# A two-block transformer on one core: full-height output products in the recurrent heads, and selected attention's masks on ScalarE

## The chip, the core and the metric

The kernel runs on one core of a Trainium2 chip. The metric is device time in microseconds of one execution, launch to end. The time given for a kernel is the median of several executions; a profile is one further execution, with the hardware profiler on. The engines are TensorE (PE: matrix products; PEld is its weight load), VectorE (DVE), ScalarE (ACT), GpSimd (POOL) and SyncE (SP, which issues the weight loads). Each runs its own queue of instructions in order, and they wait for each other by semaphores.

## The reference, cut to what matters

Input is one sequence of 512 tokens and width 1024. A first block has two layers (attention with forget gates, then sliding-window attention with sinks). The second block is the one that the change touches. Of its input projection three mixers work side by side, and their outputs go through one output product, followed by an MLP.

- Recurrent heads (4 heads, width 128): with gates f, queries q, keys k and values v, state S_t = diag(f_t) S_(t-1) + k_t v_t, output o_t = S_t q_t.
- Selected attention (4 heads, width 64): an indexer scores all earlier tokens for each query, the best 128 are kept, and a softmax runs over these alone.
- A causal depthwise convolution of 31 taps over 256 channels.

```python
o_inter = einsum(q * exp(G), S)                      # what came in with the state
A[i, j] = sum_k q[i, k] * exp(G[i, k] - G[j, k]) * k[j, k]   (j <= i, within a chunk)
o = o_inter + A @ v                                  # attention part within the chunk
_, sel = top_k(score, 128)                           # selected attention: only sel takes part
```

## The kernel before, in words

All matrix products with weights are made of three 128x512 products per tile (high part times high, low times high, high times low; lines 1069 to 1071), each unit being 8 tiles. ScalarE makes the high part of a unit of weights (`split_hi`, L2273), POOL (L633) or VectorE the low part, and SP loads the next unit once that is done. Every engine's order of work is written out by hand in its own block (`block.tensor`, `block.scalar`, `block.vector`, POOL's); there is no planner. TensorE's block holds the order that sets most of the time: between the tiles of weight products (`gemm_i`, `gemm_h`, `output_m`, `fill`) stand the small products of the mixers.

**Selected attention.** VectorE finds the best 128 scores of each query block q = 1, 2, 3 (widths 256, 384 and 512) in 16 rounds of `max` (L3143) and `match_replace` (L3144), which puts -HUGE in place of the eight largest. Then one `tensor_scalar` (L3147) turns the row into a mask in place: 0 where the value is -HUGE, NEG elsewhere. In between (`between`) VectorE does other pieces: index scores (`accumulate`), taking up transposed values (`take_sv`), and the attention logits `logits_c(k)` (L1315) of six turns k, which add the mask to TensorE's scores. The turns use query blocks 1, 2, 1, 2, 3, 3, so that `logits_c(0)` needs mask 1, `logits_c(1)` mask 2 and `logits_c(4)` mask 3. Per turn, TensorE makes the scores (`scores_c`, L1303), VectorE the logits, ScalarE the exponentials (`exps_c`, L1327), TensorE transposes them (`turn_c`, L1338), ScalarE takes the result (`take_turned_c`, L1347), and TensorE mixes the values (`mix_c`, L1355). `scores_c(k)` waits for the logits of turn k-1, since they share a bank.

**Convolution.** ScalarE forms terms (`terms`, L2493), POOL adds them (L671). There are three buffers, so that ScalarE waits when POOL is three terms behind.

**Recurrent heads.** The 512 tokens are 4 chunks of 128 (`NQ`), and each chunk has two halves of 64. The attention part within a half is built in seven rounds: TensorE's `product(t, p)` (L1893), VectorE's `raise_both` (L3174) and `joined` (L3185), which puts the product's entries of one level into `aT`, held as 128 partitions (keys of both halves) x 4 chunks x 64 (queries of the half). `product(t, 7)` (L1889) is the block between the early half's keys and the late half's queries; ScalarE's `take_first` (L2617) copies it to `a0`, that lies right behind `aT`. The output is summed in one bank O by `outputs(t)`:

- per chunk, a product over the 64 early keys, with the queries of both halves (L1926; `early_rows` reads `aT` and `a0` as one row of 128);
- per chunk but the first, the state times the raised queries (L1931), which waits for VectorE's states (L3194, `states_of`);
- per chunk, a product over the 64 late keys with the late queries (L1934).

A window of head t opens (`opened(t)`) with head t-1's last steps: turn the keys (`turn_ke`, L1900; ScalarE's `take_ke`, L2612), `updates` (L1917), `outputs`, then head t's `product(t,0)`, which needs VectorE's `raise_q(t)` (L3166). ScalarE's order within a window ends with `keys` and `factor` for the next head and `take_first`. After `outputs` follow the norm (`square_h`, `sum_h`, `root_h`), the gate, and the high and low part for the output product. In window 2 VectorE also scales the convolution's result (`conv_scaled`, L3268 and L3270).

Of the kernel before, what the change touches and what calls it, by code (L numbers as in the profile page):

```python
# [20 lines left out]
P = 128  # L21
KT = D // P
NQ = SEQ // P
# [6 lines left out]
NEG = -1e30  # L30
# [98 lines left out]

AFTER.update({"end_spread": ("a_sum0", 8), "end_root": ("a_root0", 8), "end_rows": ("a_sum1", 8), "b_fine": ("a_fine", 14)})  # L130
AFTER.update({"bk_log": ("c_softplus", 1), "bk_exp": ("c_logsig", 1), "bk_mean": ("c_sigmoid", 1), "bk_cos": ("c_silu", 1)})

# [55 lines left out]
def build(nc, a, out):  # L188
# [5 lines left out]
    with ctx:  # L194
# [30 lines left out]
        turnm = sb("turnm", [P, P])  # L225
        epsc = sb("epsc", [P, 1])
        vecT = sb("vecT", [P, N_VEC])
        sq = sb("sq", [P, 2, SEQ])
# [83 lines left out]
        aT = scr[:, 512:768].rearrange("p (c k) -> p c k", c=4)  # L312
        a0 = scr[0:64, 768:1024].rearrange("p (c k) -> p c k", c=4)
        end_rows, end_root = kd[:, 0:2, 0:256], kd[:, 2, 0:256]
# [130 lines left out]
        def half_of(p):  # L445
            bank = T[1][:, p * 256:p * 256 + 256] if p < 2 else [S[0], T[1]][p % 2][:, 0:256]
            return bank.rearrange("p (c k) -> p c k", c=4)

        def early_rows(c):

            first = aT[0:64, c, :]
            return bass.AP(first.tensor, first.offset, [list(first.ap[0]), [256, 2], [1, 64]])

# [854 lines left out]
        def logits_c(dve, k):  # L1308
            t, r = C_TURNS[k]
            for h in range(2):  # L1310
                dve.wait_ge(sem("a_scores"), 48 + 2 * k + h + 1)
                dve.wait_ge(sem("a_pT"), 45 + 2 * k + h)
                for q, at, w in A_ROUND[r]:
                    v.memset(sa[:, t, AFREE, h, q:q + 1], 0.0)
                    v.tensor_tensor_reduce(out=slot_c(k)[:, h * 512 + at:h * 512 + at + w], in0=S[h][:, at:at + w],  # L1315
                                           in1=sel[:, A_AT[q]:A_AT[q] + w], scale=-1.0, scalar=HUGE, op0=ALU.add, op1=ALU.min,
                                           accum_out=sa[:, t, LOW, h, q:q + 1]).then_inc(sem("a_logits"), 1)

        def exps_c(act, k):
# [275 lines left out]
        def _(pe):  # L1595
# [324 lines left out]
            def outputs(t):  # L1920
                pe.wait_ge(sem("h_aT"), 7 * t + 7 + since("h_aT"))
                pe.wait_ge(sem("h_a0"), t + 1 + since("h_a0"))
                if t:
                    pe.wait_ge(*mark("h_gated_lo", t))
                for c in range(NQ):
                    last = mm(O[:, c * P:(c + 1) * P], vp[0:64, c, :], early_rows(c), start=(c == 0), stop=False)  # L1926
                last.then_inc(sem("h_early"), 1)
                pe.wait_ge(sem("h_state"), t * 3 + 3 + since("h_state"))
                pe.wait_ge(sem("h_x"), 8 * t + 8 + since("h_x"))
                for c in range(1, NQ):  # L1930
                    mm(O[:, c * P:(c + 1) * P], state[:, c - 1, :], raised(t)[0][:, c * P:(c + 1) * P], start=False, stop=False)  # L1931
                pe.wait_ge(sem("h_early"), t + 1 + since("h_early"))
                for c in range(NQ):
                    last = mm(O[:, c * P + 64:(c + 1) * P], vp[64:P, c, :], aT[64:P, c, :], start=False, stop=(c == NQ - 1))  # L1934
                last.then_inc(sem("h_o"), 1)
# [128 lines left out]
            turn_sv(1)  # L2064
            gemm_i(10)
            scores_c(pe, 0)
            gemm_i(11)
            turn_c(pe, 0)
# [197 lines left out]
        def _(act):  # L2266
# [250 lines left out]
            terms(CONV_I[0], CONV_I[1])  # L2517
            raw(8)
            terms(CONV_I[1], CONV_I[2])
            raw(9)  # L2520
# [6 lines left out]

            def attend_c():
                exps_c(act, 1)
                raw(12)  # L2530
                split_h(0)
                terms(CONV_C[0], CONV_C[1])
                take_turned_c(act, 1)
                forget(0)
                split_h(1)
                exps_c(act, 2)
                terms(CONV_C[1], CONV_C[2])
                take_turned_c(act, 2)
                queries(0)
                split_h(2)  # L2540
                exps_c(act, 3)
                terms(CONV_C[2], CONV_C[3])
                take_turned_c(act, 3)
                silu_scalar_2(act, "hq", 0, kraw[:, :])
                keys(0)
                raw_h(0, 2, vraw, sem("sv_turned"), 1)
                split_h(3)
                terms(CONV_C[3], CONV_C[4])
                exps_c(act, 4)
                take_turned_c(act, 4)  # L2550
                factor(0)
                exps_c(act, 5)
                take_turned_c(act, 5)
                widen_c(act, 0)
                widen_c(act, 1)
                terms(CONV_C[4], CONV_C[5])
                raw_h(0, 3, zraw, sem("sv_turned"), 2)
# [56 lines left out]
            def take_first(t):  # L2614
                act.wait_ge(sem("h_products"), 8 * t + 8 + since("h_products"))
                wait(act, sem("h_o"), t + since("h_o"))
                s.activation(a0, half_of(7)[0:64], ACT.Copy).then_inc(sem("h_a0"), 1)  # L2617

# [13 lines left out]
            def first_window():  # L2632
                high_c(act, 0)
                high_c(act, 1)
                terms(CONV_C[5], CONV_C[6])
                take_hv(0)
                gate_1(0)
                conv_terms(0, 0)
                split_h(4)
                forget(1)  # L2640
                conv_terms(0, 1)
                conv_terms(0, 2)
                conv_terms(0, 3)
                take_first(0)
                keys(1)
                factor(1)
                silu_scalar_2(act, "h", 0, zsig)

            def window(t):
# [43 lines left out]
                if t < 3:  # L2693
                    keys(t + 1)
                    factor(t + 1)
                take_first(t)
                conv_terms(t, 7)
# [128 lines left out]
        def _(dve):  # L2826
# [7 lines left out]
            cond = vecT[:, VEC["c_2"]:VEC["c_2"] + KT]  # L2834
            v.memset(ones[:, :], 1.0)
            v.memset(epsc[:, :], EPS).then_inc(sem("ones"), 1)
            dve.wait_ge(sem("x_here0"), 32)
# [301 lines left out]
            for q in range(1, NQ):  # L3139
                part = sel[:, A_AT[q]:A_AT[q] + (q + 1) * P]  # L3140
                dve.wait_ge(sem("i_acc"), 8 * q)
                for n in range(TOPK // 8):
                    link(v.max(best[:, n % 2, :], part))  # L3143
                    link(v.match_replace(part, best[:, n % 2, :], part, -HUGE))  # L3144
                    between(q, n)

                link(v.tensor_scalar(part, part, -HUGE, NEG, ALU.not_equal, ALU.mult))  # L3147

# [27 lines left out]
            def joined(t, p):  # L3176
# [5 lines left out]
                if p == 0 and t:  # L3182
                    dve.wait_ge(sem("h_o"), t + since("h_o"))
                v.memset(stat[:, 0, 0, 0:1], 0.0)
# [143 lines left out]
            dve.wait_ge(sem("a_pT"), 58)  # L3328
            link(v.memset(scr[:, 512:768], 0.0))
            raise_q(0)  # L3330
# [285 lines left out]
```

## Time and profile before

| | us |
|---|---|
| three runs | 1198.34, 1200.15, 1200.52 (median 1200.15) |
| profiled execution | 1199.26 |
| its span, first to last instruction | 1197.5 |
| PE busy in it | 1183.4 (99%) |
| DVE, ACT, POOL busy | 807.4, 687.8, 459.0 |
| mean granted clock of TensorE | 0.998 of full |

Selected attention runs from about 585 to 680 us, the recurrent windows from 680 to 812. An engine's busy time is the union of its instructions' spans; a matrix product's span is longer than the step at which the next one starts, so that for TensorE the start-to-start distance is what one costs.

### The profile page before, as it was taken

The numbers are of one execution on the slowest core, as the hardware profiler recorded it, in microseconds if no ns is written. First come the engines' busy times: TensorE is split into PE (matmuls) and PEld (weight loads), VectorE is DVE, ScalarE is ACT, GpSimd is POOL, SyncE is SP. The second block draws the span as 40 slices with busy tenths as digits, with TensorE's granted clock in tenths as the row PEclk, the third lists the DMA queues.
The fourth block names the chain that finished last, engine by engine and source line by source line (L and its number), as shares of the span: only waits on it lengthen the run. The fifth ranks groups of instructions, "written<-read, shape, count | busy, mean of one in ns | idle before, by whom it ended". The sixth has DMA issues, their size and how long they took to land.

```text
span 1197.5 us, 19754 instructions
## 1 busy us (share of the span) xinstructions
PE 1183.4 (99%) x7102; PEld 964.1 (81%) x7102; DVE 807.4 (67%) x1839; ACT 687.8 (57%) x1333; POOL 459.0 (38%) x300
## 2 busy tenths in 40 slices
PE   9999999999999999999999999999999999999998
PEld 8777777777877777789777677778988889899897
DVE  6866767776777776766689866776761265475575
ACT  6766666675546778734567787653532353443542
POOL 0201111112520000053477697315354577576663
PEclk9999999999999999999999999999999999999999
DMA  5423354541543322352322112323363323223322
GB/s 202 159 71 106 91 174 141 159 159 53 194 121 113 95 96 92 121 160 71 114 71 71 37 54 71 123 89 120 128 193 106 106 71 118 94 100 112 106 72 71
DMA packets 41040, 131.82 MB, mean 110 GB/s; under 512 B 4576, under 2 KB 7264, under 8 KB 40944
## 3 DMA queue, kind: packets, MB, share of 16 engines
q1 hardware_dynamic: 35360, 121.39, 31.6%
q10 hardware_dynamic: 5584, 9.18, 2.5%
q8 instruction: 57, 0.93, 0.3%
q14 instruction: 39, 0.32, 0.1%
HBM read 127.10 MB, written 2.13 MB: 108 GB/s over the span
## 4 chain that ended last, share of the span: by engine, by line
PE 84%; DVE 8%; issue 4%; DMA 2%; ACT 2%; POOL 1%; SPq 0%; ACTq 0%; DVEq 0%; POOLq 0%
PE G L1069 17%; PE G L1071 16%; PE G L1070 16%; DVE adaw L3144 2%; PE G L2118 2%; PE S L1196 2%; PE G L2119 2%; PE G L2120 2%; DVE best L3143 2%; PE O L1256 2%; PE T L1235 2%; PE S L1413 1%; PE O L1476 1%; PE T L1460 1%; PE S L2119 1%
## 5 line engine op out<-in xcount | busy, mean ns | idle before, releaser
L1069 PE MATMUL G<-hi,wH 128*128 128x512 f32 x1032 | 419.0, 406 | 0.5 <-DVE xT L1164 0.4
L1071 PE MATMUL G<-hi,wL 128*128 128x512 f32 x1032 | 403.3, 391 | 0.0
L1070 PE MATMUL G<-lo,wH 128*128 128x512 f32 x1032 | 403.0, 390 | 0.0
L633 POOL TENSOR_TENSOR wL<-w,wH 128x1024 fp32r<-128x1024 f32 x89 | 219.9, 2476 | 440.1 <-ACT wH L2273 440.0
L1069 PEld LDWEIGHTS G<-hi,wH 128*128 128x128 f32 x1032 | 194.0, 188 | 55.6 <-issue 17.5
L1071 PEld LDWEIGHTS G<-hi,wL 128*128 128x128 f32 x1032 | 193.9, 188 | 42.2
L1070 PEld LDWEIGHTS G<-lo,wH 128*128 128x128 f32 x1032 | 194.4, 188 | 38.3 <-issue 1.9
L2273 ACT ACTIVATE wH<-w 128x1024 fp32r<-128x1024 f32 x140 | 147.2, 1054 | 103.8 <-DMA w<-weights_dram 53.8
L413 POOL TENSOR_TENSOR kd<-kd,band 128x256 f32<-128x256 f32 x8 | 6.5, 808 | 195.4 <-DMA kd<-c_dram 195.4
L2832 DVE TENSOR_TENSOR wL<-w,wH 128x1024 fp32r<-128x1024 f32 x51 | 62.3, 1222 | 11.0 <-ACT wH L2273 10.2
L1186 DVE CUSTOM_DVE_ANT_0 adaw<-adaw,scr 128x1024 f32<-128x1024 f32 x36 | 62.2, 1727 | 0.0
L1223 ACT ACTIVATE scr<-scr,sa 128x256 f32<-128x256 f32 (+2 forms) x64 | 35.2, 558 | 23.1 <-DVE sa L1210 23.1
L2724 ACT ACTIVATE pieceH<-O 128x512 fp32r<-128x512 f32 x22 | 13.2, 598 | 58.1 <-DVE N L3367 30.0
L2759 ACT ACTIVATE relu<-G 128x512 f32<-128x512 f32 x24 | 14.3, 596 | 50.1 <-PE G L1071 50.1
L3174 DVE TENSOR_TENSOR kd<-kd,S 128x512 f32<-128x512 f32 x28 | 19.2, 687 | 30.7 <-PE T L1893 17.4
L2119 PE MATMUL G<-sumL,pieceH 128*128 128x256 f32 x132 | 37.3, 283 | 0.0
L2120 PE MATMUL G<-sumH,pieceL 128*128 128x256 f32 x132 | 37.3, 283 | 0.0
L2118 PE MATMUL G<-sumH,pieceH 128*128 128x256 f32 x132 | 37.3, 282 | 0.0
L3386 DVE SCALAR_TENSOR_TENSOR xT<-G,modT,xT 128x256 f32<-128x256 f32 x44 | 21.2, 482 | 22.9 <-PE G L2120 22.8
L711 POOL TENSOR_TENSOR pieceL<-wp,pieceH 128x512 fp32r<-128x512 f32 x18 | 25.3, 1406 | 12.1 <-ACT pieceH L2724 11.7
L671 POOL TENSOR_TENSOR tmp<-tmp,rms 128x482 f32<-128x482 f32 (+19 forms) x20 | 24.2, 1210 | 13.7 <-ACT rms L2493 13.7
L1210 DVE CUSTOM_DVE_ANT_0 scr<-S,kd 128x256 f32<-128x256 f32 (+2 forms) x64 | 28.5, 487 | 0.0
(560 smaller groups left out, 2564.8 us busy)
## 6 DMA issues: line engine op xcount, KB each, us to landing
w<-weights_dram SPq DMA_DIRECT2D x150, 512.0 KB, 3.6
adaw<-ada_dram SPq DMA_DIRECT2D x48, 512.0 KB, 4.3
wp<-weights_dram SPq DMA_DIRECT2D x20, 512.0 KB, 4.4
kd<-c_dram ACTq DMA_DIRECT2D x16, 512.0 KB, 4.8
xT<-x_dram SPq DMA_DIRECT2D x4, 512.0 KB, 8.1
out_dram<-xT SPq DMA_DIRECT2D x8, 256.0 KB, 2.2
scr<-ca_dram SPq DMA_DIRECT2D x2, 512.0 KB, 6.3
kd<-cbias SPq DMA_DIRECT2D x8, 128.0 KB, 4.4
```

Source lines behind the costliest of these rows:

```text
L633: g.tensor_tensor(wL[:, u.slot], raw_home(u), wH[:, u.slot].bitcast(f32), ALU.subtract).then_inc(w_lo, 1)
L1069: mm(home[:, :], whi, H[:, k, :], start=(k == first), stop=False)
L1070: mm(home[:, :], whi, L[:, k, :], start=False, stop=False)
L1071: last = mm(home[:, :], wlo, H[:, k, :], start=False, stop=(k == final))
L1186: v.tensor_tensor_reduce(out=home, in0=home, in1=copy, scale=1.0, scalar=0.0, op0=ALU.mult, op1=ALU.add, accum_out=modsum[:, b.n:b.n + 1]) ...
L1210: v.tensor_tensor_reduce(out=slot[:, h * 512 + at:h * 512 + at + w], in0=S[h][:, at:at + w], in1=bias_a(n)[:, h, BIAS_AT[q]:BIAS_AT[q] + w ...
L1223: s.activation(part, part, ACT.Exp, bias=sa[:, n % 2, LOW, h, q:q + 1], scale=-1.0, accum_out=sa[:, n % 2, ASUM, h, q:q + 1]).then_inc(sem ...
L2118: mm(home, pieceH[:, at, k, :], high, start=first and k == 0, stop=False, skip_group_check=True)
L2119: mm(home, pieceH[:, at, k, :], low, start=False, stop=False, skip_group_check=True)
L2120: last = mm(home, pieceL[:, at, k, :], high, start=False, stop=(k == 3), skip_group_check=True)
L2273: s.activation(wH[:, u.slot], raw_home(u), ACT.Copy).then_inc(w_hi, 1)
L2832: v.tensor_tensor(wL[:, u.slot], w32[:, u.slot % 2], wH[:, u.slot].bitcast(f32), ALU.subtract).then_inc(w_lo, 1)
```

## The change

In the recurrent heads, `a0` goes, and with it `early_rows`. A new tile `rows` (128 partitions x 4 chunks x 128 queries) holds the whole lower-triangular attention block of each chunk: the two blocks of `aT` are copied to its diagonal by ScalarE (`take_blocks`, two copies of 64x256), `take_first` writes the off-diagonal block, and the remaining quarter is set to zero once. `outputs` makes one product over all 128 keys per chunk, and then the state products. `joined(t, 0)` waits for the copies (`h_rows`) of the head before, where it waited for `h_o`.

In selected attention, `tensor_scalar` goes from VectorE. ScalarE forms each mask with an Identity of scale -1 and bias -HUGE (`masks_c`), and `logits_c` waits for it. `scores_c(0)` moves behind two tiles of `gemm_i(11)`, `exps_c(2)`, `exps_c(3)` move ahead in ScalarE's order, and two of three terms of one convolution group move behind the last turn.

```diff
+        lowest = sb("lowest", [P, 1])
-        a0 = scr[0:64, 768:1024].rearrange("p (c k) -> p c k", c=4)
+        rows = scr[:, 0:512].rearrange("p (c k) -> p c k", c=4)
...
         def logits_c(dve, k):
             t, r = C_TURNS[k]
+            dve.wait_ge(*mark("i_mask", 3 - r))
...
+        def masks_c(act, q):
+            act.wait_ge(*mark("i_best", q))
+            part = sel[:, A_AT[q]:A_AT[q] + (q + 1) * P]
+            s.activation(part, part, ACT.Identity, scale=-1.0, bias=lowest[:, 0:1]).then_inc(sem("i_mask"), 1)
...
             def outputs(t):
-                pe.wait_ge(sem("h_aT"), 7 * t + 7 + since("h_aT"))
+                pe.wait_ge(*mark("h_rows", 2 * t + 2))
                 pe.wait_ge(sem("h_a0"), t + 1 + since("h_a0"))
...
                 for c in range(NQ):
-                    last = mm(O[:, c * P:(c + 1) * P], vp[0:64, c, :], early_rows(c), start=(c == 0), stop=False)
-                last.then_inc(sem("h_early"), 1)
+                    mm(O[:, c * P:(c + 1) * P], vp[:, c, :], rows[:, c, :], start=(c == 0), stop=False)
...
                 for c in range(1, NQ):
-                    mm(O[:, c * P:(c + 1) * P], state[:, c - 1, :], raised(t)[0][:, c * P:(c + 1) * P], start=False, stop=False)
-                pe.wait_ge(sem("h_early"), t + 1 + since("h_early"))
-                for c in range(NQ):
-                    last = mm(O[:, c * P + 64:(c + 1) * P], vp[64:P, c, :], aT[64:P, c, :], start=False, stop=(c == NQ - 1))
+                    last = mm(O[:, c * P:(c + 1) * P], state[:, c - 1, :], raised(t)[0][:, c * P:(c + 1) * P], start=False,
+                              stop=(c == NQ - 1))
...
             gemm_i(10)
+            gemm_i(11, (0, 1))
             scores_c(pe, 0)
-            gemm_i(11)
+            gemm_i(11, (2, 3, 4, 5, 6, 7))
...
             raw(8)
+            masks_c(act, 1)
...
             def attend_c():
+                masks_c(act, 2)
                 exps_c(act, 1)
...
                 take_turned_c(act, 1)
+                exps_c(act, 2)
                 forget(0)
                 split_h(1)
-                exps_c(act, 2)
                 terms(CONV_C[1], CONV_C[2])
                 take_turned_c(act, 2)
                 queries(0)
+                exps_c(act, 3)
                 split_h(2)
-                exps_c(act, 3)
...
                 split_h(3)
-                terms(CONV_C[3], CONV_C[4])
+                masks_c(act, 3)
+                terms(CONV_C[3], CONV_C[3] + 1)
                 exps_c(act, 4)
                 take_turned_c(act, 4)
                 factor(0)
                 exps_c(act, 5)
                 take_turned_c(act, 5)
+                terms(CONV_C[3] + 1, CONV_C[4])
                 widen_c(act, 0)
...
-                s.activation(a0, half_of(7)[0:64], ACT.Copy).then_inc(sem("h_a0"), 1)
+                s.activation(rows[0:64, :, 64:P], half_of(7)[0:64], ACT.Copy).then_inc(sem("h_a0"), 1)
+
+            def take_blocks(t):
+                act.wait_ge(sem("h_aT"), 7 * t + 7 + since("h_aT"))
+                wait(act, sem("h_o"), t + since("h_o"))
+                for b in range(2):
+                    half = slice(64 * b, 64 * b + 64)
+                    s.activation(rows[half, :, half], aT[half, :, :], ACT.Copy).then_inc(sem("h_rows"), 1)
...
+                take_blocks(0)
                 take_first(0)
                 keys(1)
...
                     factor(t + 1)
+                take_blocks(t)
                 take_first(t)
...
-                    link(v.match_replace(part, best[:, n % 2, :], part, -HUGE))
+                    if n < TOPK // 8 - 1:
+                        link(v.match_replace(part, best[:, n % 2, :], part, -HUGE))
+                    else:
+                        v.match_replace(part, best[:, n % 2, :], part, -HUGE).then_inc(sem("i_best"), 1)
                     between(q, n)
-
-                link(v.tensor_scalar(part, part, -HUGE, NEG, ALU.not_equal, ALU.mult))
...
                 if p == 0 and t:
-                    dve.wait_ge(sem("h_o"), t + since("h_o"))
+                    dve.wait_ge(*mark("h_rows", 2 * t))
...
-            link(v.memset(scr[:, 512:768], 0.0))
+            link(v.memset(aT[:, :, :], 0.0), v.memset(rows[64:P, :, 0:64], 0.0))
```

## Rows read from the trace of the kernel before

**Rows 1.** The page's first section: busy us (share of span) xinstructions, by engine.

```profile
PE 1183.4 (99%) x7102; PEld 964.1 (81%) x7102; DVE 807.4 (67%) x1839; ACT 687.8 (57%) x1333; POOL 459.0 (38%) x300
```

**Rows 2.** TensorE's waits, whole span: line, releaser: us in total, times, longest.

```profile
PE S L1303 <- DVE sa L1315: 1.5, 1, 1.5
...
PE O L1931 <- DVE scr L3194: 0.9, 1, 0.9
...
PE S L1303 <- ACT kd L2475: 0.7, 1, 0.7
...
PE T L1338 <- ACT scr L1327: 0.3, 1, 0.3
```

**Rows 3.** TensorE's timeline at `scores_c`: start, duration, engine, line, operation [idle before].

```profile
622.22 0.39 PE L1071 MATMUL G<-hi,wL 128*128 128x512 f32 x1
623.29 0.93 PE L1303 MATMUL S<-kd,cbias 64*128 64x256 f32 x8 [0.69 <-ACT kd L2475]
...
658.98 1.13 PE L1303 MATMUL S<-kd,cbias 64*128 64x512 f32 x4
660.03 0.53 PE L1069 MATMUL G<-hi,wH 128*128 128x512 f32 x1
...
666.49 0.39 PE L1071 MATMUL G<-hi,wL 128*128 128x512 f32 x1
668.33 1.65 PE L1303 MATMUL S<-kd,cbias 64*128 64x512 f32 x4 [1.46 <-DVE sa L1315]
669.91 1.09 PE L1338 MATMUL T<-ident,scr 128*128 128x128 f32 x8
```

**Rows 4.** TensorE's timeline at `updates`, `outputs` and `product(t,0)`, first and third head.

```profile
698.96 0.83 PE L1917 MATMUL T<-qkv,scr 128*128 128x128 f32 x6
...
702.49 1.16 PE L1926 MATMUL O<-scr,qkv 64*128 64x128 f32 x8
703.57 0.94 PE L1931 MATMUL O<-kd,scr 128*128 128x128 f32 x6
704.43 1.10 PE L1934 MATMUL O<-scr,qkv 64*128 64x64 f32 x8
705.47 0.69 PE L1893 MATMUL T<-kd 128*64 128x64 f32 x16
...
774.94 0.94 PE L1931 MATMUL O<-kd,scr 128*128 128x128 f32 x6 [0.91 <-DVE scr L3194]
...
777.07 1.12 PE L1893 MATMUL T<-kd 128*64 128x64 f32 x16
```

**Rows 5.** VectorE's masks: the line's summary (ns min/median/max), and the last one.

```profile
L3147 DVE TENSOR_SCALAR adaw<-adaw x3: 616/996/2430, 611.2 to 665.0; 128x256 f32<-128x256 f32 x1, 128x384 f32<-128x384 f32 x1, 128x512 f32<-128x512 f32 x1
...
665.02 2.43 DVE L3147 TENSOR_SCALAR adaw<-adaw 128x512 f32<-128x512 f32 x1
```

**Rows 6.** VectorE's timeline: raised queries of heads 1 and 3, scaling of the convolution.

```profile
703.13 0.69 DVE L3166 TENSOR_TENSOR kd<-S,qkv 128x512 f32<-128x512 f32 x1
...
766.45 2.52 DVE L3270 TENSOR_SCALAR tmp<-tmp,vecT 128x512 f32<-128x512 f32 x1
...
775.58 0.69 DVE L3166 TENSOR_TENSOR kd<-S,qkv 128x512 f32<-128x512 f32 x1
```

**Rows 7.** ScalarE: summaries of `take_first` and of an Identity (ns); `take_ke(0)`.

```profile
L2617 ACT ACTIVATE scr<-T x4: 360/377/379, 695.6 to 795.3; 64x256 f32<-64x256 f32 x4
...
L2488 ACT ACTIVATE tmp<-scr,vecT x2: 802/810/817, 609.4 to 610.1; 128x512 f32<-128x512 f32 x2
...
697.61 0.47 ACT L2612 ACTIVATE scr<-T 128x384 f32<-128x384 f32 x1
```

**Rows 8.** POOL's timeline: a convolution sum after an idle time, a split in window 2.

```profile
687.10 1.25 POOL L671 TENSOR_TENSOR tmp<-tmp,rms 128x497 f32<-128x497 f32 x1 [1.77 <-ACT rms L2493]
...
766.26 2.42 POOL L633 TENSOR_TENSOR wL<-w,wH 128x1024 fp32r<-128x1024 f32 x1 [4.15 <-ACT wH L2273]
```

**Rows 9.** Stretch after the third head's wait: us, busy by engine, PEclk, DMA share, GB/s.

```profile
775.00:780.00 5.00, 5.00 (x49) 4.47 (x50) 2.69 (x6) 4.12 (x8) 0.00 (x0) 0.66 0.04 16
```

More of the change, by code:

```diff
@@ L130 @@
 AFTER.update({"end_spread": ("a_sum0", 8), "end_root": ("a_root0", 8), "end_rows": ("a_sum1", 8), "b_fine": ("a_fine", 14)})
+AFTER.update({"i_best": ("c_again0", 64), "i_mask": ("c_again1", 64)})
+AFTER.update({"h_rows": ("a_bias", 24)})
 AFTER.update({"bk_log": ("c_softplus", 1), "bk_exp": ("c_logsig", 1), "bk_mean": ("c_sigmoid", 1), "bk_cos": ("c_silu", 1)})
@@ L447, in half_of @@
             return bank.rearrange("p (c k) -> p c k", c=4)
-        def early_rows(c):
-            first = aT[0:64, c, :]
-            return bass.AP(first.tensor, first.offset, [list(first.ap[0]), [256, 2], [1, 64]])
         def raw_z(t):
@@ L2835, in _ @@
             v.memset(ones[:, :], 1.0)
+            v.memset(lowest[:, :], -HUGE)
             v.memset(epsc[:, :], EPS).then_inc(sem("ones"), 1)
```

## The prediction

> **What bounds the kernel now.** I read the page's busy line first, then TensorE's waits, then the timelines around the changed lines, engine by engine. TensorE is busy 1183.4 of 1197.5 us [rows 1], so a change counts by what it takes out of TensorE's own instruction stream or out of TensorE's few waits; an edit on another engine counts only through such a wait. Four of the waits lie in the stretch that the change touches, 3.4 us in all [rows 2]: for the score products of selected attention on VectorE's logits (1.5) and on ScalarE's copy of a projection (0.7), for a transpose on ScalarE's exponentials (0.3), and in the recurrent heads for VectorE's states (0.9).
>
> **Part 1, recurrent output.** Per head, the old `outputs` issues 8 half-height products of the early rows (702.49 to 703.57, 1.08 us), 6 state products (to 704.43, 0.86 us) and 8 half-height products of the late rows (to 705.47, 1.04 us) [rows 4]. A 4-byte product shows as two records, hence 8 for 4 chunks. The new one issues 8 full-height products and the 6 state products. The state products have that very shape (128x128 by 128x128): 0.86 / 6 = 0.143 us each, so 8 cost 1.15 us. Saved per head: 1.08 + 1.04 - 1.15 = 0.97 us of TensorE, in a stretch where TensorE waits for nothing after the first, second and fourth head. Three heads give 2.9 us.
>
> Head 2 (the third) is different. There TensorE stood 0.9 us for the states [rows 2], ran the state products from 774.94, and `product(3,0)` began at 777.07 [rows 4]. That product also needs `raise_q(3)`, which ended at 775.58 + 0.69 = 776.27 [rows 6]. VectorE's chain up to there starts from the last product of the window and is not shortened, so of the 0.97 us some 0.7 remain (777.07 - 776.27, less a semaphore).
>
> The rule that speaks against this part is the Trainium skill's "TensorEngine Tiling (Array Packing)", "Theoretical Speedup": a contraction of 64 rows or fewer can run up to twice as fast, since two row tiles work side by side; then a half-height pair would cost 1.08 us and the change would lose 0.07 us per head. The trace does not bear it out here: the half-height sets pay 0.135 and 0.130 us a record beside 0.143 at full height, one after the other with the state products between [rows 4].
>
> What is added for it: two ScalarE copies of 64x256 per head (`take_blocks`). They are not in the trace; nearest are the copy of the first rows, 0.38 us [rows 7], and as an upper end a 128x512 Identity of 0.81 [rows 7]. I take 0.38, so 0.75 us per head on ScalarE, 3.0 us in all (upper end 6.5). Behind them in ScalarE's queue stand `take_first`, and for head 0 also `keys(1)`, `factor(1)` and `take_ke(0)`; for the others keys and factor of the next head come earlier in the queue. One more small memset, 0.06 to 0.3 us, lies on VectorE before `raise_q(0)`, where VectorE later waits for TensorE's spread anyway. VectorE's `joined(t,0)` now waits for the block copies of head t-1 instead of `h_o`; those end some 10 us before, at no cost.
>
> **Part 2, the masks.** VectorE loses three `tensor_scalar`: 0.62, 1.00 and 2.43 us [rows 5]. ScalarE gains three Identities of 256, 384 and 512 columns; I price each at most 0.81 us [rows 7]. Removing the first two brings VectorE's top-k chain forward by up to 1.6 us; I take 1.3, as it meets TensorE's transpose of `sv` on the way. So the last `match_replace`, ending at 665.02, ends at 663.7; with a mask of 0.81 us and two semaphores, `logits_c(4)` starts at 664.7 instead of 667.45, and its first half (0.69 us) is there at 665.4. TensorE came to `scores_c(5)` at 666.49 + 0.23 = 666.72, and with 1.0 us won before it comes at 665.7: no wait. Lost there before: 668.33 - 666.72 = 1.6, and the products themselves took 1.58 us to 669.91 where the same form takes 1.05 (658.98 to 660.03) [rows 3], since the second half's logits were also late. Gain 2.1 us. Next to come late would be `exps_c(4)` and `exps_c(5)`; both are moved ahead of two convolution terms for that.
>
> If ScalarE is late, `logits_c` holds VectorE, and behind it the rest of the top-k. For masks 1 and 2 there are several us of room. Mask 3 stands behind `split_h(3)`, which can wait for a weight transfer.
>
> **Part 3, the order.** `scores_c(0)` now follows two tiles of `gemm_i(11)` (6 products, 1.4 us at a step of 0.23), which covers the 0.7 us that it waited for ScalarE after 622.22 [rows 2, 3]. Its weights were split long before. `exps_c(2)` goes ahead of `forget(0)` and a split, into idle time of ScalarE; it takes away the 0.3 us [rows 2]. `exps_c(3)` ahead of `split_h(2)` delays that split by 1.2 us, and with it POOL's low part and the weight load that SP holds until it is done; that unit is used more than 25 us later, so nothing. Sum of parts 2 and 3: 0.7 + 0.3 + 2.1 = 3.1 us, with 0 and 3.6 as ends.
>
> **What is late next.** With TensorE 3.1 us early, the first window meets ScalarE, which is paced by POOL's convolution sums. ScalarE took the turned keys (`take_ke(0)`) at 697.61 and ended at 698.08; TensorE's `updates(0)` came at 698.96 [rows 4, 7]. New: wanted at 695.9, ScalarE 0.75 us more to do, so it must gain 2.9 us. POOL stood idle 1.8 us before 687.10 [rows 8] for a term that sits behind ScalarE's `take_hv` and `gate_1`, and these wait for TensorE; so that part moves with TensorE. I reckon a gain of 2 to 3 us. `raise_q(1)` ended at 703.82 [rows 6]; with the same gain it is there at 701.2, when TensorE wants it (705.47 - 3.1 - 1.0 = 701.4). I take off 0.3 us for both places. In windows 2 and 3 ScalarE had caught up with TensorE before `take_first`, so nothing more.
>
> **Sum:** 3.1 + 2.9 + 0.7 - 0.3 = 6.4 us. The profiled execution took 1199.26 us (span 1197.50 and 1.76 around it): 1192.9. The three runs have a median of 1200.15, 0.9 above it: 1193.8. I forecast 1193.3.
>
> **Rivals.**
> *A, the wait in window 3 goes as well.* VectorE's `conv_scaled` there contains a `tensor_scalar` of 2.52 us that ended at 768.97, 0.3 after POOL's split (766.26 to 768.68) [rows 6, 8]; it began 0.2 us after POOL. With the block copies, ScalarE hands POOL that split up to 0.7 us later, so VectorE may be first. The Trainium skill's "SBUF — State Buffer", section "Who interferes with whom", has this as a lock on a shared port pair, which whoever starts first holds for its whole instruction. Then most of the 0.9 us stall goes, and the half clock after it: the granted clock is 0.66 over 775 to 780 [rows 9], some 3.4 us at 1.2 GHz, 1.7 us of work. Against: the next `tensor_scalar` then meets the same split. Gain 6.4 + 2.5 = 8.9: 1190.7.
> *B, mask 3 late.* ScalarE waits for a weight in `split_h(3)`, or for its projection, and the 2.1 us are given back: 1195.4.
> *C, POOL's pace holds ScalarE.* Then TensorE waits in the first window until ScalarE's old time, and the 3.1 us of parts 2 and 3 go: 1196.4. For it: POOL has hardly a gap from 687 to 720. Against: the gap before 687.10.
> *D, slower.* As C, and in each of the three windows the new wait of TensorE is followed by a half clock as in rows 9 (1.7 us lost each) while `product(t,0)` waits out the 0.97 us: 3.6 - 2.9 - 5.1 = -4.4 us, 1203.7. It decides where ScalarE's `take_ke` or VectorE's `raise_q` comes over 0.9 us after TensorE, the length of the wait before the lower clock here. Against: the 1.5 us wait at 667 shows the products after it at their usual pace.
> *E, nothing.* Gains and new waits cancel: 1199 to 1200.
>
> **Numbers.** Forecast 0.50 (its own range 1191.6 to 1195.0), A 0.15, B 0.12, C 0.13, D 0.05, E 0.05. A measurement here tells 0.2% (2.4 us) from no change; that is 1197.7 and below for faster. Faster 0.87, same 0.08, slower 0.05. The range 1190.2 to 1197.2 leaves out D, E, and the ends of A and C.
>
> **What would show it.** Right: no `tensor_scalar` between the top-k steps; TensorE's wait for L1315 gone and `scores_c(5)` at 1.1 us; from the first of the full-height products to `product(t,0)` 2.0 us instead of 3.0; TensorE 3 us early at `product(0,0)` and about 5 us at `product(2,0)`. Wrong: a new wait of TensorE at the updates or at `product(1,0)` over 1 us; a lower granted clock in more than the one place; full-height records over 0.15 us; ScalarE at mask 3 later than VectorE's last `match_replace` by over 1 us.

## The result, and the profile after

The changed kernel took **1191.61 us** (median of 6 runs, 1189.99 to 1194.04); beside it, on the same chip, the kernel before took 1199.49 (6 runs, 1196.73 to 1200.52). The ratio is 0.9944 with a 95% interval of 0.9929 to 0.9958, a gain of 5.0 to 8.5 us. Forecast were 1193.3, as a gain of 6.4 on the profiled execution: the case with the chance of 0.50, and its own range (1191.6 to 1195.0) just holds the median.

The profiled execution of after took 1194.04 us (span 1192.3), the slowest of its six. First, its page's busy line, to be read beside [rows 1]:

```profile
PE 1178.5 (99%) x7070; PEld 960.6 (81%) x7070; DVE 803.6 (67%) x1838; ACT 692.5 (58%) x1344; POOL 459.4 (39%) x300
```

TensorE has 32 records and 4.9 us less, VectorE 3.8 us less, ScalarE 4.7 us more. The 32 records are 8 per head: two half-height sets of 8 became one set of 8.

Now TensorE's waits between 600 and 830 us of after (line, releaser: us in total, times, longest), beside [rows 2]:

```profile
PE O L1935 <- DVE scr L3213: 1.3, 1, 1.3
PE T L1898 <- DVE kd L3185: 0.9, 2, 0.5
PE G L1067 <- DVE qkv L3115: 0.5, 1, 0.5
PE T L1898 <- DVE og L1391: 0.2, 1, 0.2
```

Of the four waits of before, three are gone: both at `scores_c`, and the transpose for the exponentials. The fourth, for VectorE's states (L1935 now), grew from 0.9 to 1.3. New are two waits of `product(t,0)` for VectorE's raised queries (L1898 for L3185, heads 1 and 3), one of a weight product for `queries_2` (L3115), and 0.2 us at `product(0,0)` for VectorE's last step of selected attention (L1391).

Then the attention part, TensorE's timeline of after (start, us, engine, line, operation, [idle before]), beside [rows 3]:

```profile
625.06 0.39 PE L1069 MATMUL G<-hi,wL 128*128 128x512 f32 x1
625.38 0.92 PE L1301 MATMUL S<-kd,cbias 64*128 64x256 f32 x8
...
664.00 0.47 PE L1067 MATMUL G<-hi,wH 128*128 128x512 f32 x1 [0.51 <-DVE qkv L3115]
...
666.60 0.39 PE L1069 MATMUL G<-hi,wL 128*128 128x512 f32 x1
666.92 1.61 PE L1301 MATMUL S<-kd,cbias 64*128 64x512 f32 x4
668.46 0.77 PE L1343 MATMUL T<-ident,scr 128*128 128x128 f32 x5
```

`scores_c(0)` follows the weight product before it at once, and so does `scores_c(5)`. But the latter still lasts 1.54 us to the next product, where the same form takes 1.05 [rows 3]. VectorE's and ScalarE's timelines of after show why the second half of its logits is late. The last `match_replace` and the first half of `logits_c(4)`:

```profile
664.57 0.68 DVE L3165 MATCH_REPLACE8 adaw<-best,adaw 128x512 f32<-128x512 f32 x1
666.04 0.69 DVE L1314 CUSTOM_DVE_ANT_0 scr<-S,adaw 128x512 f32<-128x512 f32 x1 [0.80 <-issue]
```

and ScalarE's mask between them, which waited only for that `match_replace`:

```profile
665.28 0.72 ACT L1322 ACTIVATE adaw<-adaw,lowest 128x512 f32<-128x512 f32 x1 [1.01 <-DVE adaw L3165]
```

So mask 3 is not late by ScalarE: it takes 0.72 us where VectorE's took 2.43 [rows 5], and VectorE stands 0.8 us for it.

Last, the heads, TensorE's timeline of after for heads 0, 2 and 3, beside [rows 4]:

```profile
698.01 0.94 PE L1922 MATMUL T<-qkv,scr 128*128 128x128 f32 x6
...
701.56 1.05 PE L1931 MATMUL O<-scr,qkv 128*128 128x128 f32 x8
702.45 0.83 PE L1935 MATMUL O<-kd,scr 128*128 128x128 f32 x6
703.76 0.69 PE L1898 MATMUL T<-kd 128*64 128x64 f32 x16 [0.48 <-DVE kd L3185]
...
769.86 1.05 PE L1931 MATMUL O<-scr,qkv 128*128 128x128 f32 x8
772.20 0.94 PE L1935 MATMUL O<-kd,scr 128*128 128x128 f32 x6 [1.28 <-DVE scr L3213]
773.58 1.06 PE L1898 MATMUL T<-kd 128*64 128x64 f32 x16 [0.45 <-DVE kd L3185]
...
797.29 1.05 PE L1931 MATMUL O<-scr,qkv 128*128 128x128 f32 x8
798.18 0.83 PE L1935 MATMUL O<-kd,scr 128*128 128x128 f32 x6
798.77 0.48 PE L1067 MATMUL S<-hi,wH 128*128 128x512 f32 x1
```

The last head, where nothing is waited for, shows the bare cost: 8 full-height records in 0.89 us (0.111 each), 6 state records in 0.59 (0.098 each), 1.48 us in all. Before, the three sets took 2.98 [rows 4]. The state records themselves became cheaper: they took 0.143 each between half-height sets.

**Where the gain arose.** The two profiled executions can't be compared by absolute time. After's is 1.5 us later than before's already at the transposes of the values ahead of `gemm_i(10)`, which the change does not touch (616.54 in before, 618.03 in after, the product of `zraw`): its granted clock fell once far upstream, as this stretch of after shows (us, busy by engine, PEclk, DMA share, GB/s); before's has 1.00 there.

```profile
320.00:330.00 10.00, 9.57 (x44) 7.81 (x43) 8.03 (x12) 3.26 (x6) 4.31 (x2) 0.83 0.23 70
```

So I count from those transposes on. The table gives TensorE's arrival at four places and the end of the span, in us after them; each number is a start in TensorE's timeline less the start of that transpose. (`sum_h(3)` is the norm's product behind the last head's outputs.)

| | product(0,0) | product(1,0) | product(2,0) | product(3,0) | sum_h(3) | end of span |
|---|---|---|---|---|---|---|
| before | 63.46 | 88.93 | 122.41 | 160.53 | 187.85 | 580.96 |
| after | 60.77 | 85.73 | 118.05 | 155.55 | 181.67 | 574.27 |
| gain up to there | 2.69 | 3.20 | 4.36 | 4.98 | 6.18 | 6.69 |
| gain of the stretch | 2.69 | 0.51 | 1.16 | 0.62 | 1.20 | 0.51 |
| its term in the forecast | 3.1 | 0.7 | 1.0 | 0.7 | 1.0 | 0 |

The end's 6.69 agrees with the ratio above (0.56% of 1199.49 is 6.7); the two medians lie 7.9 us apart, within the interval.

### The profile page after: what moved, and what is told of

The parts are those of the page before. It is cut to its first block and busy times, and to the rows that moved or that the text cites. A ratio compares the mean times of both kernels' runs of the same rounds, so it can differ in the third digit from the quotient of the medians.

```text
span 1192.3 us, 19706 instructions
## 1 busy us (share of the span) xinstructions
PE 1178.5 (99%) x7070; PEld 960.6 (81%) x7070; DVE 803.6 (67%) x1838; ACT 692.5 (58%) x1344; POOL 459.4 (39%) x300
## 5 line engine op out<-in xcount | busy, mean ns | idle before, releaser
L1244 ACT ACTIVATE scr<-T 128x384 f32<-128x384 f32 (+1 forms) x48 | 22.7, 525 | 8.1 <-PE T L1233 6.7
```

## The experiments

Theory: the gain is the sum of TensorE's shortened stream in the heads and of the removed waits in selected attention; what it misses was given back as waits for VectorE. Rivals: that the heads' part gives nothing of its own because of new waits; that order alone does the work of the masks; and that the block copies on ScalarE, not VectorE, hold the windows. Kernels of one group ran on one chip beside the kernel before.

**First group: the parts apart** (before: 1199.92).

*e1_heads*: the kernel before with only the full-height products and the block copies; masks and order as before.

```diff
-    last = mm(O[:, c * P:(c + 1) * P], vp[0:64, c, :], early_rows(c), start=(c == 0), stop=False)
+    mm(O[:, c * P:(c + 1) * P], vp[:, c, :], rows[:, c, :], start=(c == 0), stop=False)
...
+ take_blocks(0)
  take_first(0)
```

> The kernel before with the recurrent heads' part alone (full-height products, block copies). My theory: the gain is TensorE's own steps. In the trace of the changed kernel a head's output products take 0.89 + 0.59 = 1.5 us instead of 3.0 us, so three heads give 1.5 us each and the third, where TensorE waits for VectorE's states and raised queries, 0.6 us: 5.1 us, about 1194.4 against 1199.5. No new wait in the first window, since without the masks TensorE comes there late enough. Rival 1 (what I had reckoned, 0.97 us a head): 3.6 us, 1195.9. Rival 2 (the gain is in waits that the masks remove, the products give little): under 1.5 us.

Measured: 1194.30 us, ratio 0.9948 (0.9929 to 0.9967). Its waits show all four of before, the two at `scores_c` at their old size:

```profile
PE S L1301 <- DVE sa L1313: 1.4, 1, 1.4
PE O L1934 <- DVE scr L3206: 1.3, 1, 1.3
PE T L1897 <- DVE kd L3178: 0.9, 2, 0.5
PE S L1301 <- ACT kd L2476: 0.7, 1, 0.7
PE T L1342 <- ACT scr L1331: 0.3, 1, 0.3
```

So the heads' part alone gives 0.3 to 0.7%. It lengthens the wait for L3206 (0.9 before, 1.3 now) and brings the two for L3178 by itself: they belong to this part, not to the earlier arrival from the attention. The expectation had no new wait in the first window, and 0.48 us came at `product(1,0)`. From `product(0,0)` to `sum_h(3)` e1's trace takes 120.6 us against 124.4 before. These 3.8 us lie nearer to the 3.6 of the first rival than to the 5.1 expected, and by this sum alone the two are not told apart; the steps tell them apart (0.89 us for the 8 records at full height; e4 below), and the new wait is a part of what is missing.

*e2_masks_order*: the kernel before with the masks on ScalarE and the new order; heads as before.

```diff
+ dve.wait_ge(*mark("i_mask", 3 - r))            # logits_c
+ masks_c(act, 3)                                # ScalarE; VectorE's tensor_scalar removed
...
+ gemm_i(11, (0, 1))
  scores_c(pe, 0)
- gemm_i(11)
+ gemm_i(11, (2, 3, 4, 5, 6, 7))
```

> The kernel before with the masks on ScalarE and the new order, heads as before. My theory: TensorE is 2.7 to 2.9 us early at product(0,0), gives back 0.2 to 0.5 us at the updates and at product(1,0), where it waits for ScalarE and VectorE: gain 2.3 to 2.8 us, about 1197.0. Rival (ScalarE, paced by POOL's sums, takes it all back in the windows): same as before, 1199.5, with a wait of 2 us or more in the first window.

*e3_order*: the new order alone; VectorE keeps its three `tensor_scalar`.

```diff
  take_turned_c(act, 1)
+ exps_c(act, 2)
  forget(0)
  split_h(1)
- exps_c(act, 2)
...
+ gemm_i(11, (0, 1))
  scores_c(pe, 0)
- gemm_i(11)
+ gemm_i(11, (2, 3, 4, 5, 6, 7))
```

> The kernel before with the new order alone, masks by VectorE. My theory: the order removes the waits of 0.7 and 0.3 us and no more; the 1.5 us wait at scores_c(5) stays, since the third mask still ends late on VectorE: gain 1.0 to 1.6 us, about 1198.2, so that the masks are worth 1.2 to 1.6 us of the pair. Rival (all of it is order): as e2_masks_order, within 0.4 us, and the wait at scores_c(5) is gone.

Measured: e2 1196.98 (12 runs; 0.9974, 0.9959 to 0.9990), e3 1197.00 (12 runs; 0.9979, 0.9967 to 0.9992). The medians don't separate them. The traces do: `product(0,0)` comes 60.52 us after the transposes in e2, 61.83 in e3, 63.46 before. By the traces, then, the order is worth 1.6 us and the masks 1.3 on top. In the windows e2 gives nothing back: it is 2.94 us early at `product(0,0)` and 2.99 at `product(2,0)`, where up to 0.5 was expected to go. In e3 the wait at `scores_c(5)` went too, against the expectation and against what part 2 held for the masks' gain alone. It moved, as the first of e3's waits shows:

```profile
PE G L1072 <- DVE qkv L3109: 1.8, 1, 1.8
```

TensorE now stood 1.8 us at a weight product (`gemm_h(0,3)`) for `queries_2`, which overwrites what that product's bank holds, and so came to `scores_c(5)` late enough. In e2 that wait is 0.5 us: the masks' 1.3 us show there. Also VectorE's mask cost less there than in before (VectorE's timeline of e3):

```profile
664.83 0.53 DVE L3159 TENSOR_SCALAR adaw<-adaw 128x512 f32<-128x512 f32 x1
```

By POOL's timelines, a split had run since 662.69 and ended 0.25 us after this start; in before the mask began 0.25 us after a split did (665.02 [rows 5] and 664.77) and took 2.43. So a part of the masks' price hangs on where they fall against POOL's splits.

*e4_halves*: the changed kernel, but the products again at half height, out of the same `rows`. The copies stay.

```diff
- mm(O[:, c * P:(c + 1) * P], vp[:, c, :], rows[:, c, :], start=(c == 0), stop=False)
+ last = mm(O[:, c * P:(c + 1) * P], vp[0:64, c, :], rows[0:64, c, :], start=(c == 0), stop=False)
...
+ for c in range(NQ):
+     last = mm(O[:, c * P + 64:(c + 1) * P], vp[64:P, c, :], rows[64:P, c, 64:P], start=False, stop=(c == NQ - 1))
```

> The changed kernel, with the attention part issued again as half-height products in the old order (early keys, state, late keys); copies, waits and masks as changed. My theory: steps go back to 0.135, 0.143 and 0.130 us a record, 3.0 us a head; the first window's wait of 0.5 us and the third's of 1.3 us swallow part: slower than the changed kernel by 4 to 5 us, 1196. Rival (steps are the same, the gain came from dropping TensorE's wait for its own early products, h_early): with that wait in, steps 0.11 us, and one idle time before the late products.

Measured: 1196.56 us, ratio 0.9967 (0.9949 to 0.9986); end of span 576.66 us after the transposes, 2.4 later than after. The two ratios' intervals overlap, so the traces have to decide. TensorE's timeline of e4 at the first head:

```profile
704.07 1.16 PE L1931 MATMUL O<-scr,qkv 64*128 64x128 f32 x8
705.15 0.94 PE L1936 MATMUL O<-kd,scr 128*128 128x128 f32 x6
706.02 1.10 PE L1939 MATMUL O<-scr,qkv 64*128 64x64 f32 x8
707.05 0.69 PE L1898 MATMUL T<-kd 128*64 128x64 f32 x16
```

1.08, 0.87 and 1.03 us: the steps of [rows 4] again, the state records at 0.145 among them. Copies and inputs are equal, and the wait for the early products (`h_early`) is back without an idle time: the shape of the attention products, with the number and order that go with it, is the cause, 2.98 us at half height against 1.48. Only 2.4 of the expected 4 to 5 us show at the end, for two reasons. Up to `product(3,0)` e4 loses 2.42 (157.97 against 155.55), since after stands there for VectorE and ScalarE. From there to `sum_h(3)` e4 needs 26.10 us and after 26.12, but after's clock had fallen there and e4's had not; e5 below, with after's products and the full clock, takes 24.61. With these 1.5 us it is 3.9.

The Trainium skill's "TensorEngine Tiling (Array Packing)", "Key Properties", says that changing the tiling mode drains TensorE. e4 against after agrees in sign: the same six state products lose 0.28 us between half-height sets. That drains are the reason, or the whole of it, no run here shows, nor what half-height products cost among their own kind.

**Second group: who holds the windows** (before: 1200.83).

*e5_conv_late*: the changed kernel, with `conv_scaled` taken from window 2 and put behind head 3's raised queries. The wait for the states in window 2 was VectorE's, and VectorE had this work ahead of them:

```diff
  raise_q(t)
+ if t == 3:
+     for k in range(2):
+         conv_scaled(k)
...
  raise_both(t, 7)
- if t == 2:
-     for k in range(2):
-         conv_scaled(k)
```

> The changed kernel, with VectorE's scaling of the convolution (conv_scaled) moved from the end of window 2 to behind raise_q(3). My theory: TensorE's waits in the third head's outputs (1.3 us) and at product(3,0) (0.45 us) are that scaling's 4.5 us on VectorE, and the lower granted clock after them goes with them (0.87 and 0.79 over 770 to 780, 3.4 us at 1.2 GHz, 1.7 us of work): gain over the changed kernel 1.7 to 3.6 us, 1188 to 1190. Rival (the states wait for something else, as the turned keys or the powers): the waits stay, 1191.6; or they come back later, where ScalarE waits for the scaled convolution.

Measured: **1187.99 us** (5 runs, 1187.79 to 1188.77), ratio 0.9894 (0.9875 to 0.9912). VectorE's timeline of after shows what was taken away:

```profile
762.79 0.75 DVE L3287 SCALAR_TENSOR_TENSOR tmp<-tmp,vecT,rinv 128x512 f32<-128x512 f32 x1
763.57 0.49 DVE L3289 TENSOR_SCALAR tmp<-tmp,vecT 128x512 f32<-128x512 f32 x1
763.98 2.90 DVE L3287 SCALAR_TENSOR_TENSOR tmp<-tmp,vecT,rinv 128x512 f32<-128x512 f32 x1
...
771.41 0.73 DVE L3213 SCALAR_TENSOR_TENSOR scr<-scr,dec,T 128x128 f32<-128x128 f32 x2
```

and POOL's, what ran beside it:

```profile
763.89 2.43 POOL L631 TENSOR_TENSOR wL<-w,wH 128x1024 fp32r<-128x1024 f32 x1 [4.63 <-ACT wH L2276]
```

The reader sees rival A's first step happen: the `tensor_scalar` began 0.32 us ahead of POOL's split and took 0.49 us, not the 2.52 of [rows 6]. But the next instruction met the split, took 2.90 us instead of 0.75, and ended 0.56 us after POOL. In e5 the same two instructions, away from any split, take 0.75 and 0.49 us by the groups of VectorE's lines. (In the Trainium skill's "SBUF — State Buffer", "Who interferes with whom", a VectorE instruction with two inputs from SBUF also contends with POOL's reads; the 2.90 agrees.)

TensorE's timeline of e5 at the third head:

```profile
767.40 1.05 PE L1931 MATMUL O<-scr,qkv 128*128 128x128 f32 x8
768.29 0.83 PE L1935 MATMUL O<-kd,scr 128*128 128x128 f32 x6
...
769.05 0.69 PE L1898 MATMUL T<-kd 128*64 128x64 f32 x16
```

No wait is left at this head, and 1.65 us lie from outputs to `product(3,0)` where after has 3.72. The waits don't come back later either: from `sum_h(3)` to the end of its span e5 takes 392.5 us, like the others. Behind the third head the clock differs too. The windows of after, beside [rows 9]:

```profile
770.00:775.00 5.00, 3.27 (x43) 2.89 (x43) 3.85 (x10) 3.70 (x7) 0.00 (x0) 0.87 0.36 105
775.00:780.00 5.00, 5.00 (x40) 3.89 (x37) 2.82 (x8) 2.69 (x5) 0.00 (x0) 0.79 0.00 0
```

and of e5:

```profile
770.00:775.00 5.00, 5.00 (x43) 3.67 (x39) 4.12 (x12) 3.78 (x7) 0.00 (x0) 1.00 0.02 7
775.00:780.00 5.00, 5.00 (x48) 3.64 (x47) 3.79 (x8) 4.45 (x8) 0.00 (x0) 1.00 0.02 5
```

The 3.6 us between after and e5 at `sum_h(3)` (181.67 and 178.06) split so: 2.1 up to `product(3,0)` (155.55 and 153.45), the waits; 1.5 from there to `sum_h(3)` (26.12 and 24.61), the clock. That the 1.5 is the clock and not the moved work shows in e8 (below), which keeps `conv_scaled` in window 2 and TensorE's two waits (1.14 and 0.45 us): its clock stayed at 1.00 and the same stretch took 24.60. So 2.1 us are what the move gives by itself; the rest depends on whether the clock falls.

*e6_factor_first*: e5, with the next head's keys and factor ahead of the block copies in the first window.

```diff
- take_blocks(0)
- take_first(0)
  keys(1)
  factor(1)
+ take_blocks(0)
+ take_first(0)
```

> As e5_conv_late, and in the first window ScalarE's keys(1) and factor(1) stand ahead of the block copies and take_first. My theory: VectorE's clamped(1) waits for factor(1), which comes 1.25 us earlier, so raise_q(1) is no longer late and the wait of 0.5 us at product(1,0) goes: 0.5 us below e5_conv_late. take_ke(0) stays as late, so the 0.3 us at the updates stays. Rival (raise_q(1) is held by the queries' sigmoid, which waits behind two weight splits): no change in that wait.

Measured: 1189.53 (0.9906, 0.9889 to 0.9923), no better than e5. The wait of `product(1,0)` for L3185 stayed at 0.5 us and `updates(0)` got one of 0.3 for ScalarE's `take_ke` (L2619). So `raise_q(1)` is not held by keys and factor standing where they do, as the rival had it.

*e8_copies_twice*: the changed kernel with every block copy doubled, the second into a scratch tile.

```diff
  for b in range(2):
      half = slice(64 * b, 64 * b + 64)
+     s.activation(relu[half, 0:256].rearrange("p (c k) -> p c k", c=4), aT[half, :, :], ACT.Copy)
      s.activation(rows[half, :, half], aT[half, :, :], ACT.Copy).then_inc(sem("h_rows"), 1)
```

> The changed kernel with ScalarE's block copies made twice (the second pair into a free tile): 0.8 us more on ScalarE a head. My theory: only the first head feels it, since there the copies stand ahead of factor(1) and take_ke(0): waits at the updates and at product(1,0) grow by up to 0.8 us, total 0.5 to 0.9 us over the changed kernel. Rival (ScalarE is the bound of all windows): 2.5 us or more, with new waits of TensorE in each window.

Measured: 1192.87 (0.9930, 0.9913 to 0.9946); the ratio doesn't separate it from after. By the traces, it is 0.63 us late at `product(1,0)` (86.36 against 85.73) and another 0.60 at `product(2,0)` (119.28 against 118.05), and nothing more at `product(3,0)`, which waits for VectorE. TensorE's waits in e8 name ScalarE where after's name none:

```profile
PE T L1922 <- ACT scr L2619: 1.1, 2, 0.7
```

So in windows 1 and 2 the copies have next to no cover: doubling them (some 0.8 us more per head) costs TensorE 0.6 in each, where the expectation had the first alone. ScalarE is not the bound of all windows, as the rival had it (2.5 us or more). e8's windows behind the third head, with the waits in the first of them:

```profile
770.00:775.00 5.00, 3.41 (x49) 2.92 (x47) 4.26 (x12) 3.25 (x6) 0.66 (x1) 1.00 0.37 138
775.00:780.00 5.00, 5.00 (x43) 3.67 (x39) 3.87 (x11) 3.16 (x6) 0.00 (x0) 1.00 0.00 0
```

**Third group: what else can be had behind e5** (before: 1199.45).

*e9_sigmoid_first*: e5, with one weight split of window 1 behind the sigmoid that `queries_2(1)` needs.

```diff
- split_h(4 * t + 2)
+ else:
+     split_h(4 * t + 2)
  silu_scalar_2(act, "hq", t, kraw[:, :])
+ if t == 1:
+     split_h(6)
```

> As e5_conv_late, and in window 1 ScalarE's split_h(6) stands behind the queries' sigmoid. My theory now: raise_q(1) is held by that sigmoid, which stood behind two weight splits, so TensorE's wait of 0.5 us at product(1,0) goes: 0.3 to 0.5 us earlier at product(1,0) in the trace, about 1187.6. Rival (it is factor(1), and so the powers, that come late): the wait stays.

*e10_blocks_late*: e9, with the block copies of head t-1 at the start of window t, behind the queries.

```diff
- take_blocks(0)
  take_first(0)
...
  take_ke(t - 1)
  queries(t)
+ take_blocks(t - 1)
...
- take_blocks(t)
  take_first(t)
...
  take_ke(3)
+ take_blocks(3)
```

> As e9_sigmoid_first, and the block copies of head t-1 stand behind queries(t), where outputs(t-1) still needs them only later. My theory: e8_copies_twice cost 0.6 us in each of the first two windows, so the copies stand on the path to take_ke and the queries there; moved behind, they give back up to 0.7 us in each of these: 0.8 to 1.4 us below e9, about 1186.5. Rival (they now hold up the queries' sigmoid or outputs itself): no gain, and a wait of TensorE at the full-height products.

*e5_again*: e5 once more, to be compared with e9 and e10 on their chip.

> e5_conv_late once more, on the same chip as the two others, so that they can be compared: 1188.0, as before, within 0.8 us.

Measured: e9 1190.24 (0.9929, 0.9910 to 0.9947), e10 1190.43 (0.9925, 0.9912 to 0.9938), e5_again 1190.41 (0.9920, 0.9907 to 0.9932). Neither edit is worth anything that can be measured, against the 0.8 to 1.4 us expected of e10. e5 itself took 2.4 us more than on its first chip, outside the 0.8 expected. In the traces, e9 comes to `product(1,0)` 0.41 us earlier than e5 (85.32 against 85.73), and the wait for L3185 is gone: `raise_q(1)` had been held by that sigmoid behind a split. At `product(2,0)` all of it has been given back (118.04 against 118.05). e9's waits hold a new one behind `product(1,0)`:

```profile
PE G L1067 <- DVE scr L1081: 0.5, 1, 0.5
```

The next weight product waits 0.5 us for VectorE's product of the gate (L1081). e10 comes to `product(1,0)` another 0.56 earlier (84.76), and the wait for L1081 is 0.6: 0.17 are left at `product(2,0)` (117.87). So ScalarE's order in window 1 only chose where TensorE stands for VectorE.

The best version is e5, the changed kernel with `conv_scaled` moved: 0.9894 and 0.9920 of the kernel before on two chips, after 0.9944. By these ratios it is 6.0 and 2.9 us faster than after. The interval of its first runs lies below after's (0.9912 against 0.9929); that of the second overlaps it a little (0.9932), so those runs do not tell the two apart.

## Why the prediction was right, step by step

The total was right (6.4 forecast; 6.7 by the trace and by the ratio, 7.9 between the medians). Not every term was, and some errors cancelled, which is luck: the parts before `sum_h(3)` make 6.2 of the 6.7, and the rest came from code that no part was about. The median lies 0.01 us inside the forecast's own range, while the six runs spread over 4 us.

- **TensorE bounds the kernel; only its stream and waits count.** Right. VectorE's 3.8 us less and ScalarE's 4.7 us more show in no other place than TensorE's waits.
- **Part 1, "0.86 / 6 = 0.143 us each, so 8 cost 1.15 us".** Mis-sized. That row was taken between half-height sets, which made it dear. With full height throughout, the eight cost 0.89 us and the state products 0.59 instead of 0.86. The saving is 1.5 us per head, not 0.97 (last head: 2.98 less 1.48). Cleanly seen in traces without a drop of the clock there: from `product(3,0)` to `sum_h(3)` it is 26.07 us in e2 (157.25 to 183.32) and 24.61 in e5. In before and after the stretch is 27.32 and 26.12, both with a lowered clock. The test "from the first of the full-height products to `product(t,0)` 2.0 us" thus came out lower where nothing waits.
- **"I take off 0.3 us for both places."** Too little. The first window gave back 0.48 at `product(1,0)` and some 0.25 at the updates: in after they begin (698.01) as soon as ScalarE's turned keys end (697.49 + 0.47). The early arrival alone did not make the latter; the block copies came on top. ScalarE's `take_ke(0)` in e2, which has no copies, and in after:

```profile
695.31 0.47 ACT L2627 ACTIVATE scr<-T 128x384 f32<-128x384 f32 x1
697.49 0.47 ACT L2619 ACTIVATE scr<-T 128x384 f32<-128x384 f32 x1
```

  Counted from the transposes it begins at 78.14 in e2 and at 79.46 in after (81.07 in before). So ScalarE did gain what was hoped for (2.9 us, where 2 to 3 were reckoned), and e2, without copies, waits in neither place; e10, whose copies stand behind, does not wait at the updates either (78.45). Up to `product(1,0)` the stretch gained 0.51 us instead of 1.5. The larger saving and the larger waits offset each other, so that 0.51 stands against a forecast of 0.7.
- **"In windows 2 and 3 ScalarE had caught up", so nothing more.** Wrong for window 2, which gained 1.16 instead of 1.5: in after `product(2,0)` begins as VectorE's raised queries end, 0.3 us late (1.78 us from the first full-height product instead of 1.48). The cover on ScalarE is thin there too (e8).

```profile
735.34 0.69 DVE L3185 TENSOR_TENSOR kd<-S,qkv 128x512 f32<-128x512 f32 x1 [0.45 <-issue]
736.08 0.69 PE L1898 MATMUL T<-kd 128*64 128x64 f32 x16
```

- **Third head, 0.7.** Right in size (0.62) and cause: VectorE's chain up to `raise_q(3)` was not shortened, and TensorE waits for it in two places (1.28 and 0.45) instead of one. That this chain starts with `conv_scaled` beside POOL's split was said under rival A alone; e5, which moves it, has no wait left there.
- **Part 2, 2.1 us by the masks.** Mis-sized: 1.3 by the traces of e2 and e3. The order alone already moved TensorE past the wait at `scores_c(5)`, at the price of one at `gemm_h(0,3)`; the late second half, 0.5 us, stayed. That bank's wait for `queries_2` was not among the things said to come late next.
- **Part 3, 1.0 us.** Mis-sized the other way: 1.6 by the trace of e3, which holds the moved wait. Together 2.9 in e2 and 2.7 in after, against 3.1.
- **Mask 3.** Right: ScalarE was ready, and rival B did not occur.
- **Rival A.** Its first step occurred and its gain did not, for the reason that stood against it, with one correction: the next to meet the split was a `scalar_tensor_tensor`, not a `tensor_scalar`. What A sought was to be had by moving the work (e5).
- **Rivals C, D, E.** Not seen. C's POOL did not hold ScalarE: in e2 `take_ke(0)` came 2.9 us earlier, with TensorE 2.9 early. D's half clock in each window did not come; the clock fell behind the third head alone, as in before.
- **Left open.** The last 0.5 us of the table were not predicted. From `sum_h(3)` to the end, in code that no kernel here changes, before's execution took 393.1 us, after's 392.6, those of e1 to e5 392.4 to 392.7; where before's lost 0.5 was not traced.

## What to carry to other kernels

Take the duration of a new operation from rows with its future neighbours, not only of its shape: the same 128x128 by 128x128 products took 0.143 us between half-height sets and 0.098 among full-height ones. Where a wait grows, look in the queue of the engine that ends it for work that the next step doesn't need; here two scaled tiles ahead of the states cost 2.1 us of waits, and 1.5 more in an execution whose clock fell behind them. Count a change from the last common point of both traces, since a lower clock far upstream moved one of them by 1.5 us.

## What the runs showed of the hardware

- Small products of full height are dearer between half-height sets: the state products take 0.145 us a record there (e4) and 0.098 behind full-height ones (after). The half-height sets of that sequence take 0.135 and 0.129, the full-height set in after 0.111.
- The granted clock after a wait of TensorE is not settled by the wait. After 0.91 us at the third head it fell to 0.66 in before [rows 9]; in e2, TensorE stood 0.95 us at the same place and the clock stayed at 1.00, as in e8 (1.14 and 0.45 us). e2's windows:

```profile
770.00:775.00 5.00, 4.05 (x44) 3.32 (x44) 4.15 (x11) 3.39 (x6) 0.10 (x1) 1.00 0.35 105
775.00:780.00 5.00, 5.00 (x54) 3.85 (x51) 3.50 (x10) 3.00 (x6) 0.00 (x0) 1.00 0.01 3
```

  At the wait of some 1.45 us for `scores_c(5)`, it stayed at 1.00 over 670 to 675 in before and fell to 0.66 in e1, whose window is:

```profile
670.00:675.00 5.00, 5.00 (x31) 3.79 (x30) 2.97 (x8) 3.12 (x7) 0.24 (x1) 0.66 0.03 8
```

  The 0.66 is a mean of two levels: behind e1's wait its weight products step at 0.43 us (671.4 to 673.1), and at 0.23 before and after that. So the cost of a wait is its length plus, in some executions, about 1.5 us (26.12 in after against 24.60 in e8).
- VectorE beside POOL: the 128x512 `tensor_scalar` of the mask took 2.43 us when it began 0.25 us after the start of a POOL split [rows 5] and 0.53 when it began 0.25 us before a split's end (e3); the `scalar_tensor_tensor` took 2.90 beside a split and 0.75 without.
